# Page products of the sample ahead of the V products in each slot of the pair loop

### What does this kernel compute?

```python
def fox_prompt(q, k, v, logf):      # 1024 tokens, 16 heads of 64, causal
    ...
    return fox_attend(q_i, c_i, q_pos, k, v, cum_kT, k_pos)   # blocks of 128 queries

def fox_sample(q, k, v, logf, ck, cv, clogf, page_table):
    k_past = ck[page_table].reshape(DB, past, H, Dh)          # 16 pages for each sequence
    v_past = cv[page_table].reshape(DB, past, H, Dh)
    ...
    o = fox_attend(q, cum_new, q_pos, k_all, v_all, cum_kT, k_pos)

def fox_attend(q, cum_q, q_pos, k, v, cum_kT, k_pos):
    s = jnp.einsum('bqhd,bkhd->bhqk', q, k) * (HEAD_DIM ** -0.5)
    s = s + cum_q - cum_kT                                    # forget gates
    p = jax.nn.softmax(jnp.where(mask, s, NEG_INF), axis=-1)
    return jnp.einsum('bhqk,bkhd->bqhd', p, v)
```

### Which lines change?

Within a slot the loop over the page products stands ahead of `values`, `turn_block` and `fill(rest)` instead of behind them. The order in which the loads are issued and the other engines' programs are as before.

```diff
                     if n == 3:
                         sample_spread(i)
+                    for g in range(NPG):
+                        if PRODUCT_SLOT[g] == n:
+                            value_page(i, g)
                     if n > TURN:
                         values(i, n - TURN - 1)
                     if n >= TURN:
                         turn_block(i, n - TURN)
                     fill(rest)
-                    for g in range(NPG):
-                        if PRODUCT_SLOT[g] == n:
-                            value_page(i, g)
                 value_new()
                 sample_sum(i)
```

### What did one profiled run look like?

How to read it: one execution, slowest core, us unless ns; L and a number is a source line. 1 busy time by engine, 2 the same in 40 slices (tenths; PEclk the granted TensorE clock), 3 DMA queues, 4 the chain that set the end, 5 groups by cost and what they waited for, 6 DMA issues and landing times.

```text
span 2833.6 us, 44077 instructions
## 1 busy us (share of the span) xinstructions
PE 2698.9 (95%) x17527; PEld 2482.8 (88%) x17527; DVE 1076.5 (38%) x1236; ACT 890.4 (31%) x1535; POOL 1124.5 (40%) x490
## 2 busy tenths in 40 slices
PE   6969999999879999999999999999999999999997
PEld 4546766666569999999999999999999999999997
DVE  6756666766542321221222243333232122122224
ACT  4146666666653321111111141111232111111123
POOL 5376566666305333233333362222433333233334
PEclk8989999999889999999999999999999999999999
DMA  6666777776571111111111111111111111111112
GB/s 233 216 203 230 258 261 252 240 240 235 174 240 56 46 40 50 45 41 55 45 37 52 41 56 46 45 44 44 46 45 39 55 47 37 52 46 42 54 34 79
DMA packets 287260, 290.53 MB, mean 103 GB/s; under 512 B 11475, under 2 KB 249044, under 8 KB 287014
## 3 DMA queue, kind: packets, MB, share of 16 engines
q1 hardware_dynamic: 265730, 275.25, 30.3%
q10 hardware_dynamic: 21268, 12.63, 1.4%
q0 software_dynamic: 144, 1.05, 0.1%
HBM read 267.65 MB, written 21.28 MB: 102 GB/s over the span
## 4 chain that ended last, share of the span: by engine, by line
PE 81%; POOL 6%; DMA 4%; DVE 4%; ACT 2%; issue 1%; SPq 1%; ACTq 0%; DVEq 0%; POOLq 0%
PE PS L1182 69%; POOL kpage L645 4%; DMA vpage<-in_cache_v 2%; PE PS L1356 2%; DMA kpage<-in_cache_k 2%; PE PS L1298 2%; PE PS L1396 1%; PE PS L1333 1%; PE PS L1398 1%; PE PS L1397 1%; PE PS L1370 1%; PE PS L1372 1%; ACT probs L859 1%; DVE nmax L1779 1%; POOL raw L654 1%
## 5 line engine op out<-in xcount | busy, mean ns | idle before, releaser
L605 POOL TENSOR_TENSOR w_lo<-raw,w_hi 128x1024 fp32r<-128x1024 f32 (+1 forms) x193 | 463.1, 2399 | 1205.9 <-ACT w_hi L779 1205.9
L779 ACT ACTIVATE w_hi<-raw 128x1024 fp32r<-128x1024 f32 (+1 forms) x193 | 204.1, 1057 | 1258.5 <-PE PS L1182 1246.2
L1182 PE MATMUL PS<-a_hi,w_hi 128*128 128x344 f32 x2712 | 576.3, 321 | 5.5 <-DVE xf L1612 4.5
L1182 PE MATMUL PS<-a_lo,w_hi 128*128 128x344 f32 x2712 | 575.9, 321 | 0.0
L1182 PE MATMUL PS<-a_hi,w_lo 128*128 128x344 f32 x2712 | 573.0, 320 | 0.0
L1591 DVE SCALAR_TENSOR_TENSOR t<-PS,rinv 128x1032 f32<-128x1032 f32 x112 | 138.0, 1233 | 876.1 <-PE PS L1182 874.5
L1182 PEld LDWEIGHTS PS<-a_hi,w_hi 128*128 128x128 f32 x2712 | 456.8, 188 | 5.9 <-DVE xf L1612 4.6
L1182 PEld LDWEIGHTS PS<-a_lo,w_hi 128*128 128x128 f32 x2712 | 459.4, 189 | 0.0
L1182 PEld LDWEIGHTS PS<-a_hi,w_lo 128*128 128x128 f32 x2712 | 452.2, 188 | 0.0
L645 POOL TENSOR_TENSOR kpage<-kpage,q_bc 128x1024 f32<-128x1024 f32 x128 | 303.6, 2386 | 198.1 <-DMA kpage<-in_cache_k 166.5
L1182 PE MATMUL PS<-b_hi,w_hi 128*128 128x344 f32 x1440 | 308.4, 323 | 12.3 <-DVE b_lo L1943 12.2
(11 more groups left out here) (236 smaller groups left out, 2939.5 us busy)
## 6 DMA issues: line engine op xcount, KB each, us to landing
kpage<-in_cache_k SPq DMA_DIRECT2D x128, 512.0 KB, 4.5
vpage<-in_cache_v SPq DMA_DIRECT2D x128, 512.0 KB, 5.1
raw<-in_w_ffn_in SPq DMA_DIRECT2D x88, 512.0 KB, 3.8
wseg<-in_attn_w_qkvf SPq DMA_DIRECT2D x12, 1024.0 KB, 5.3
raw<-in_attn_w_qkvf SPq DMA_DIRECT2D x24, 512.0 KB, 4.4
raw<-in_w_ffn_out SPq DMA_DIRECT2D x32, 384.0 KB, 3.4
raw<-in_conv_w_in SPq DMA_DIRECT2D x24, 512.0 KB, 3.8
raw<-in_w_ffn_out SPq DMA_DIRECT2D x32, 320.0 KB, 3.1
```

The lines of the kernel that those rows point to most:

```text
L605: gp.tensor_tensor(w_lo[s][:, 0:kts, 0:cols], raw[s][:, 0:kts, 0:cols], w_hi[s][:, 0:kts, 0:cols].bitcast(F32), ALU.subtract).then_inc(w_l ...
L779: act.activation(w_hi[s][:, :, 0:cols], raw[s][:, :, 0:cols], ACT.Copy).then_inc(w_hid[s], 1)
L1182: ins = pe.matmul(g[:, b, :], w[:, k, :], x[:, k, b * TB:(b + 1) * TB], start=k == 0 and n == 0, stop=k == kts - 1 and n == 2)
```

### What were the times without the change?

| | |
|---|---|
| median of 3 runs | 2832.23 us (2828.47 to 2838.03) |
| the profiled execution | 2835.53 us, span 2833.6 us |
| TensorE (PE) busy | 2698.9 us, 95% of the span |
| VectorE / ScalarE / GpSimd busy | 1076.5 / 890.4 / 1124.5 us |
| mean granted TensorE clock | 0.982 |
| PE busy from 520 to 600 us (inside the pair loop) | 76.55 of 80 us |
| PE busy from 760 to 840 us (its end) | 56.78 of 80 us |

### What was expected?

TensorE was taken to pace the pair loop. Page waits of 7 to 18 us, say 12, less about 2 us taken back, gave 10 us more: 2842 us, range 2828 to 2856.

### Faster or slower?

New time over old: 1.0157, so slower.

The kernel now takes 2879.34 us (2872.48 to 2880.70) against 2831.92 us before: 1.0157 times the time, with a 95% interval of 1.0144 to 1.0169, or 47 us more. The profiled execution has a span of 2876.1 us. Behind the pair loop nothing changed: TensorE is busy for 1951.15 of 1974 us there, before for 1950.56 of 1973 us. The time was lost in the loop.

A forecast was written before the change was run, and what follows sets the result against it.

The forecast's parts named there:

- What bounds the loop: Pair loop: TensorE does most of the pacing, busy nearly all the time; its page waits come to 7.0 us over eight times.
- That the queue would not follow: Value-page loads, three pages ahead: their queue also waits for key pages and weights, which the change does not speed up.
- The sum over the turn: Page 4 in slot 7: 1.0 to 2.6 us of wait per pair, over seven pairs 7 to 18 us, say 12.
- The turn that gave 1.0 us: Page 4, slot 7: load issued 538.72, landed 543.7, product 545.33; margin 1.6 us against a 2.6 us advance.
- The cost of a wait: Page products in the pair loop: a page not landed also holds up the 2.6 us of work now behind it.
- The order by itself: Page products moved ahead within a slot: no instruction added or removed; a landed page costs the same at either place.
- What would be taken back: TensorE's wait for the low halves of the turned probabilities: about 2 us, covered by the page product in front.
- The way to no loss: Freed buffers let page loads go out as much earlier; later waits for exponentials absorb the rest; time stays at 2832 us.

### Why the prediction had the direction right and the size wrong

**The main cause.** The kernel became 47 us slower because TensorE now asks for each value page some 2.5 us or more earlier in its slot (a slot is one of the 15 steps of a turn of the loop; in slot 8 the products began 4.62 us after the slot's scores before and 2.12 us after them now), while the loads of the pages that it waits for do not go out earlier. In one turn the load of page 3 went out 11.2 us after the scores of slot 4 before and 11.8 us after them now, the loads of pages 11 and 12 from 7.2 us after the scores of slot 10 before and from 7.6 us now. One SyncE queue issues them in program order, behind key-page loads that wait for VectorE and weight loads that wait for GpSimd, and neither of those is moved by the change. TensorE works in order, so every page that is not there holds up the V products, transposes and projection steps that used to fill that time. Two runs show it from both sides. With the new order kept and the products reading a resident tile, so that no page is waited for, the kernel took 2831.0 us. With the new order kept and the value loads put first in each slot of the queue, it took 2835.0 us, ratio 1.0004 to before (0.9995 to 1.0014).

**What bounds the loop: right.** The prediction held that TensorE paces the loop and that a wait added there counts in full. Page waits over the loop rose by 26.4 us, and the idle time of TensorE over the seven turns with projection steps by 26.1 us. With the page products of slots 11 to 14 alone put back to their old place the kernel took 2854.2 us, so 25 of the 47 us came back.

**That the queue would not follow: right.** The prediction said that the loads also wait for key pages and weights, which the change does not speed up. Value loads put ahead of the key loads alone gave 28 us back (2851.5 us), weight loads put last alone gave 12 us (2867.5 us).

**The sum over the turn: the step that failed.** The prediction worked the margin out for one page of a turn, page 4 in slot 7, found a loss of 1.0 to 2.6 us, took that as the loss of the turn and multiplied it by seven turns, "7 to 18 us, say 12". For page 4 that was too much: its waits went from 3.4 to 6.1 us over the loop, 2.7 us more. (The turn that gave 1.0 us was also misjudged: the load took 6.3 us to land and not about 5, so its margin was 0.3 us in place of 1.6.) The loss stood at pages of which the prediction said nothing, page 3 in slot 6 and pages 11 and 12 in slot 12: together 24.2 us of waits over the loop, where before they had 0.3 us. The numbers were in the trace of before, which has a median of 5.1 us from issue to landing of a value page. By that median, as an estimate, page 3, issued at 534.85 with its product at about 540.6, had a margin of 0.7 us against an advance of 2.6 us. The loads for slot 12 went out from 563.55 on and the products ran at 570.31, a margin of 1.7 us at most against an advance of 3.3 us.

**The cost of a wait: counted as its length alone.** Of the 42.0 us by which the seven turns grew, 26.1 us are idle time; in the other 15.9 us TensorE was busy longer with the same work. The order by itself accounts for 7.6 us of these (next paragraph). Part of the rest is in the clock of TensorE. In the new order the granted clock fell to 0.50, the lower of its levels of 1.2 and 2.4 GHz, for some 4 us in five places of the seven turns, against three in the old order. Taking busy time times the missing share of the clock, in steps of half a us, an estimate is 8.5 us lost to it in the new order and 5.1 us in the old one, so 3.4 us more. One of the five came behind the two page waits of slot 12, of 1.85 and 0.74 us: V products that follow each other took 0.41 us in place of 0.28. By the Trainium skill (page "TensorE: Matmul & The Clock Gate", section "HAM oscillation — how this bites in real kernels"), a kernel that waits for DMA ahead of each stretch of work has its clock brought down by the waits, so that each stretch starts slow. With a granted clock of 0.50 behind these two waits and 1.00 ahead of them this trace agrees; behind another such pair, of 1.34 and 0.68 us, it stayed at 1.00. The remaining 5 us or so were not told apart.

**The order by itself: left out.** With no page wait in either order the new one takes 7.8 us more (2831.0 against 2823.2 us). The prediction had this at zero: a page that has landed was to cost the same at either place. The first page product of a turn now waits up to 1.6 us for the sample's exponentials, 8.1 us from 250 us on, but later waits for the scores' exponentials shrink by nearly as much, so that the idle time of the seven turns differs by 1.4 us alone. What grew is busy time, by 7.6 us. The first V product of a slot takes 0.39 us behind a page product, 0.28 us behind a projection step, and the V products of that group took 6.3 us more in all. Why it is longer there was not tested.

**What would be taken back: not borne out.** The wait for the low halves of the turned probabilities was to lose about 2 us. It went from 2.4 to 1.3 us, but with no page wait it was 2.8 us in either order, so the new place does not cover it.

**The way to no loss, as it was named,** was that the loads would go out as much earlier as the products, and that later waits for exponentials would absorb the rest. The loads did not; when the queue was rearranged so that they could, the time was that of before.

### What carries over to other kernels?

When a consumer is moved earlier, take for every load that feeds it the issue time plus the landing time and compare it with the new place, over the whole loop and not for one example; what matters is whether the load's trigger moves along. A queue that waits on semaphores in program order passes one producer's delay on to every load behind it (here two value loads went out 4.9 us after their buffers were free), so the order of issues has to follow the order of use. Here new order and matching queue together only came back to the time of before: page waits were nearly gone, but the new order costs 7.8 us by itself. The old order with the value loads put first was not run; without any page wait the old order took 2823.2 us.

### What was not expected of the hardware?

Two short waits of TensorE, 1.85 and 0.74 us with 0.61 us of work between them, were followed by about 3 us at a granted clock of 0.50. V products of 128x256 went from 0.28 to 0.41 us, and projection steps right behind them were back at 0.39 us:

```profile
601.13 1.03 PE L1298 MATMUL PS<-vpage,ps 128*4 128x256 f32 x8 [0.74 <-DMA vpage<-in_cache_v]
...
602.47 0.41 PE L1372 MATMUL PS<-pt_lo,v_pack 128*128 128x256 f32 x1
...
605.28 0.39 PE L1397 MATMUL PS<-a_lo,w_hi 128*128 128x512 f32 x1
```

Not every such pair did this. Waits of 1.34 and 0.68 us, also with 0.61 us of work between them, ended at 691.31 and left the clock at 1.00 (us from and to, length, TensorE busy, granted clock, DMA share, GB/s):

```profile
602.10:603.00 0.90, 0.90 (x8) 0.50 1.04 405
...
688.00:692.00 4.00, 1.99 (x20) 1.00 1.02 408
692.00:696.00 4.00, 4.00 (x29) 1.00 0.92 310
```
